# Weight transfers of three units into a ring of five places, in place of two units into seven

**Trace summary.** One profiled execution on the slowest core, in us unless ns is written; L12 is line 12 of the kernel. 1 busy time (PEld: TensorE's weight loads), 2 busy tenths in 40 slices (PEclk: granted clock), 3 DMA queues, 4 the chain that ended last, 5 costly groups with the idle time before them and its releaser, 6 DMA issues.

```text
span 640.6 us, 10019 instructions; the slowest of 8 cores (638.7 to 641.5 us)
## 1 busy us (share of the span) xinstructions
PE 586.3 (92%) x4178; PEld 355.0 (55%) x4178; DVE 162.8 (25%) x325; ACT 164.2 (26%) x382; POOL 23.6 (4%) x31
## 2 busy tenths in 40 slices
PE   3778999999999999999999999999999999966685
PEld 2225677676676756555566566666666567411132
DVE  2031231322221246221692440000233510211001
ACT  1111454333442431222111311123265222000020
POOL 1000300000000000000000000000010000000000
PEclk9979999999999999999999999999999999999988
DMA  8999999999999999999999999999999999999994
GB/s 254 337 335 337 335 333 339 330 329 334 339 326 331 332 340 333 337 338 332 343 330 335 339 333 338 331 337 338 313 330 339 339 339 342 324 330 336 341 337 160
DMA packets 29965, 210.12 MB, mean 328 GB/s; under 512 B 3297, under 2 KB 3937, under 8 KB 4833
## 3 DMA queue, kind: packets, MB, share of 16 engines
q1 hardware_dynamic: 29922, 209.50, 97.7%
HBM read 208.96 MB, written 0.52 MB: 327 GB/s over the span
## 4 chain that ended last, share of the span: by engine, by line
PE 72%; DMA 21%; DVE 4%; ACT 1%; issue 1%; DVEq 0%; SPq 0%; ACTq 0%
PE ps L1047 27%; DMA raw<-stream 20%; PE ps L1204 7%; PE ps L1067 6%; PE ps L1183 5%; PE ps L1129 4%; PE ps L1184 3%; PE ps L1185 3%; PE ps L1131 3%; PE ps L1130 3%; PE ps L1081 2%; DMA ik_raw<-ikw 2%; PE ps L1095 2%; PE ps L1178 1%; PE ps L1135 1%; PE ps L1125 1%
## 5 line engine op out<-in xcount | busy, mean ns | idle before, releaser
L1047 PE MATMUL ps<-raw,own 128*64 128x512 f32 x832 | 201.9, 613 | 5.9 <-DMA raw<-stream 4.6
L1047 PEld LDWEIGHTS ps<-raw,own 128*64 128x64 f32 x832 | 54.7, 139 | 92.4 <-issue 80.4
L869 ACT ACTIVATE ut<-ps,cst 128x512 f32<-128x512 f32 (+1 forms) x48 | 29.6, 616 | 141.0 <-PE ps L1178 115.7
L1496 DVE SCALAR_TENSOR_TENSOR tr<-ps,cst,tr 128x384 fp32r<-128x384 f32 (+1 forms) x48 | 27.5, 573 | 136.2 <-ACT tr L852 136.2
L1067 PEld LDWEIGHTS ps<-raw,q 128*64 128x64 f32 x768 | 43.2, 137 | 23.7 <-issue 22.9
L1067 PE MATMUL ps<-raw,q 128*64 128x128 f32 x768 | 51.3, 275 | 3.0 <-DVE tr L1496 1.4
L836 ACT ACTIVATE kz<-ps 128x512 f32<-128x512 f32 (+1 forms) x48 | 25.3, 527 | 105.7 <-PE ps L1067 105.6
L1204 PE MATMUL ps<-raw,ut 128*64 128x128 f32 x768 | 52.3, 279 | 0.0
L1183 PE MATMUL ps<-pt_hi,xh 128*128 128x512 f32 (+1 forms) x128 | 46.2, 361 | 0.7 <-DVE mark L1590 0.7
L1204 PEld LDWEIGHTS ps<-raw,ut 128*64 128x64 f32 x768 | 41.0, 136 | 6.3 <-issue 0.6
L1183 PEld LDWEIGHTS ps<-pt_hi,xh 128*128 128x128 f32 x128 | 24.0, 187 | 32.5 <-issue 29.5
(11 more groups left out here) (208 smaller groups left out, 640.0 us busy)
## 6 DMA issues: line engine op xcount, KB each, us to landing
raw<-stream SPq DMA_DIRECT2D x196, 1024.0 KB, 13.4
raw<-stream SPq DMA_DIRECT2D x3, 512.0 KB, 18.9
ik_raw<-ikw SPq DMA_DIRECT2D x1, 640.0 KB, 11.3
x_again<-own_rows SPq DMA_DIRECT2D x1, 512.0 KB, 7.5
out<-o_rows SPq DMA_DIRECT2D x2, 256.0 KB, 2.1
raw<-stream SPq DMA_DIRECT2D x1, 384.0 KB, 18.3
cst<-consts SPq DMA_DIRECT2D x1, 150.0 KB, 7.9
raw<-stream SPq DMA_DIRECT2D x1, 128.0 KB, 18.1
```

Of the source, the lines that this page charges most:

```text
L869: nc.scalar.activation(dst, src, ACT.Copy, scale=nw[:, col:col + 1]).then_inc(u_ready, 1)
L1047: ins = mm(ps[T * par:T * par + T, GROUP_BANKS[p], :], rows[:, k, :], w[:, GC * par:GC * par + GC], start=k == 0, stop=k == units_of(name) ...
L1496: V.scalar_tensor_tensor(out=lo, in0=ps[:, keys_bank(n), 0 if m == M else P:columns(m)], scalar=nw[:, col:col + 1], in1=hi.bitcast(F32), o ...
```

**Timings so far.**

| what | value |
| --- | --- |
| time, median of 2 runs | 644.35 us (643.49 to 645.21) |
| time of the profiled execution | 643.48 us |
| its span, slowest core | 641.5 us (all cores 638.7 to 641.5) |
| TensorE busy | 586.3 us, 92% of the span on the page |
| DMA queue of the stream | 209.50 MB, 97.7% of 16 DMA engines |
| mean HBM read | 327 GB/s |
| granted TensorE clock, mean by core | 0.989 to 0.996 |
| 1 MB transfers of the stream | 196, 13.4 us from issue to landing (median) |

**Computes.**

```python
def hybrid_layer(x, mem, ...):          # x (1, 512, 2048), mem (1, 256, 2048), float32
    h = rms_norm(x, pre_norm_w)
    z = h @ w_in                        # 2048 x 18512, split in 16 parts
    ...
    y_ret = jax.nn.silu(rg) * head_group_norm(o_ret, ret_gn_w)     # retention, 8 heads of 128
    y_dsa = jax.nn.silu(ag) * o_dsa     # top-128 sparse attention with ALiBi, 8 heads of 128
    y_mem = jax.nn.silu(mg) * memory_cross_attention(mq, mem, mem_norm_w, w_mem_kv)
    merged = (jax.nn.sigmoid(g_ret) * (y_ret @ w_up_ret)           # each w_up 1024 x 2048
              + jax.nn.sigmoid(g_dsa) * (y_dsa @ w_up_dsa)
              + jax.nn.sigmoid(g_mem) * (y_mem @ w_up_mem))
    return x + rms_norm(merged @ w_o, post_norm_w)                 # w_o 2048 x 2048
```

**Change tried.** The stream has the same units and bytes. Each transfer now takes three units (1.5 MB, one row of 12 KB for each partition), and the ring has five places, 15 units in place of 14. Unit 0 is fetched by itself, and the last six units are cut as shown. Four KB more of SBUF go to the ring; in exchange tile 1 of the turned tiles lies in the room of `rkx`, and memory tile 1 in another. The planner gets the new grouping and two other constants, and so deals units and steps in another order.

```diff
@@ -74,8 +74,8 @@
 PT_AT = {0: 0, 1: 512, 3: 896, 2: 1024}
 PT_ROUNDS = ((0,), (1, 3), (2,))
-PAIRS = 7
-WOVEN = 3
+TRIPLES = 5
+WOVEN = 2
 LAG, TILES = 3, 5
...
@@ -85,7 +85,7 @@
 MEMORY_COST = {"T": 0.3, "S": 0.45, "S2": 0.4, "U": 0.9}
 READING = {"xt": 2.3, "mt": 2.1, "PT": 2.1, "ik": 1.2, "idx": 1.1, "turn": 1.3, "spread": 2.0, "spare": 1.3, "iw": 0.6,
            "iw2": 0.6, "score": 2.0}
-PROJECTION_COST, UNIT_US, FIRST_LANDED, SHORTEST_FETCH = 0.875, 1.55, 10.7, 7.0
+PROJECTION_COST, UNIT_US, FIRST_LANDED, SHORTEST_FETCH = 0.875, 1.54, 10.7, 8.0
 COPIED, SPLIT_UP, GROUP_READ = 1.1, 2.2, 1.3
 MEM_FILLS, KEPT_BACK = 7, 4
 TURN_AFTER, NORM_AFTER = 3, 5
...
@@ -160,13 +160,13 @@
     def unit(*what):
         nonlocal clock, pe, kz_at
         u = len(units)
-        if u % 2:
-            landed.append(landed[-1])
-        elif u < 2 * PAIRS:
+        if u % 3:
+            landed.append(landed[-1] if u > 1 else FIRST_LANDED + UNIT_US)
+        elif u < 3 * TRIPLES:
             landed.append(FIRST_LANDED + UNIT_US * u)
         else:
-            free = max(used[u - 2 * PAIRS], used[u - 2 * PAIRS + 1])
-            landed.append(max(landed[-1] + 2 * UNIT_US, free + SHORTEST_FETCH))
+            free = max(used[u - 3 * TRIPLES:u - 3 * TRIPLES + 3])
+            landed.append(max(landed[-1] + 3 * UNIT_US, free + SHORTEST_FETCH))
         if what[0] in KEPT:
             unit_at[what] = u
             used.append(pe)
...
@@ -419,13 +419,14 @@
 WEIGHT = [sum(w[0] not in KEPT for w in UNITS[:u]) for u in range(len(UNITS) + 1)]
 SPLIT = [sum(w[0] in KEPT for w in UNITS[:u]) for u in range(len(UNITS) + 1)]
 UNIT_OF = {what: u for u, what in enumerate(UNITS)}
+ALONE = (0,) + tuple(range(len(UNITS) - 4, len(UNITS) - 1))
 MISC_AT = {it: m for m, it in enumerate(it for it in SCHEDULE if it[0] in IN_ORDER)}
 def raw_slot(u):
-    return u // 2 % PAIRS, u // 2 // PAIRS
+    return u // 3 % TRIPLES, u // 3 // TRIPLES
 GROUPS = list(dict.fromkeys(w[:2] for w in UNITS if w[0] in GROUP_COL))
...
@@ -499,7 +500,7 @@
         def sem(name):
             return ctx.enter_context(nc.semaphore(name))
-        raw, _ = place("raw", [P, PAIRS, 2, UNIT])
+        raw, _ = place("raw", [P, TRIPLES, 3, UNIT])
         own, _ = place("own", [P, KT, T])
         zs, _ = place("zs", [P, GC])
...
@@ -528,7 +529,7 @@
                 pt_whole[m], _ = place(f"pt_whole{m}", [P, P], at=at + 4 * PT_AT[BLOCKS - 1])
         pw, _ = place("pw", [P, SPAN])
         bias, at_bias = place("bias", [P, SPAN])
-        rkx, _ = place("rkx", [P, SPAN])
+        rkx, at_rkx = place("rkx", [P, SPAN])
         rmem, _ = place("rmem", [P, MEM])
         q0, at_q0 = place("q0", [P, 8, T])
         q1, at_q1 = place("q1", [P, 8, T])
...
@@ -555,10 +556,11 @@
         root, _ = place("root", [P, 4])
         x_sums, _ = place("x_sums", [P, BLOCKS, KT // 2])
         m_sums, _ = place("m_sums", [P, 2, KT // 2])
-        tile_at = [room(4096) for _ in range(3)] + [at_sq + 4096, at_pta]
+        tile_at = [room(4096), at_rkx, room(4096), at_sq + 4096, at_pta]
         tiles = [place(f"tile{n}", [P, 2, SPLIT_COLS], F32R, at=at)[0] for n, at in enumerate(tile_at)]
         whole = [place(f"whole{n}", [P, 2, P], at=at + 8 * SPLIT_COLS)[0] for n, at in enumerate(tile_at)]
-        mem_tiles = [place(f"mem_tile{n}", [P, 2, SEQ], F32R, at=at)[0] for n, at in enumerate(tile_at[:3])]
+        mem_tiles = [place(f"mem_tile{n}", [P, 2, SEQ], F32R, at=at)[0]
+                     for n, at in enumerate((tile_at[0], at_ptr + 6144, tile_at[2]))]
         twice, ident, nw = cst[:, 0:P], cst[:, P + 4:2 * P + 4], cst[:, 2 * P + 4:]
         pos, pos_t, logg, nslope = [cst[:, P + n:P + n + 1] for n in range(4)]
...
@@ -593,10 +595,10 @@
         y_of = {"um": y_mem, "ur": y_ret, "ud": y_dsa}
         q_of = {R: q1, A: q0, M: q1}
-        raw_in = [sem(f"raw_in{i}") for i in range(PAIRS)]
+        raw_in = [sem(f"raw_in{i}") for i in range(TRIPLES)]
+        alone_in = {u: sem(f"alone_in{u}") for u in ALONE}
         small_in, ik_in, post_in, stored = sem("small_in"), sem("ik_in"), sem("post_in"), sem("stored")
         last_in, half_done, root_ready = [sem("last_in0"), sem("last_in1")], sem("half_done"), sem("root_ready")
-        early_in = sem("early_in")
         own_turned, own_sum, post_full, post_ready = (sem("own_turned"), sem("own_sum"), sem("post_full"),
                                                       sem("post_ready"))
         hi_ready, lo_dve, lo_pool, used = sem("hi_ready"), sem("lo_dve"), sem("lo_pool"), sem("used")
...
@@ -697,9 +699,9 @@
         @block.sync
         def _(sp):
-            def pair(v):
-                slot = v % PAIRS
-                for before in (2 * (v - PAIRS), 2 * (v - PAIRS) + 1):
+            def triple(v):
+                slot = v % TRIPLES
+                for before in range(3 * (v - TRIPLES), 3 * (v - TRIPLES) + 3):
                     if before < 0:
                         continue
...
@@ -710,32 +712,39 @@
                         sp.wait_ge(misc_full, last_turn(before))
                     else:
                         sp.wait_ge(used, WEIGHT[before] + 1)
-                if v == len(UNITS) // 2 - 2:
-
-                    sp.dma_start(raw[:, slot, 0, :], stream[v // WOVEN, :, v % WOVEN, 0, :]).then_inc(early_in, 16)
-                    sp.dma_start(raw[:, slot, 1, :], stream[v // WOVEN, :, v % WOVEN, 1, :]).then_inc(raw_in[slot], 16)
+                src = stream[v // WOVEN, :, v % WOVEN]
+                if v == 0:
+
+                    sp.dma_start(raw[:, slot, 0, :], src[:, 0, :]).then_inc(alone_in[0], 16)
+                    sp.dma_start(raw[:, slot, 1:3, :], src[:, 1:3, :]).then_inc(raw_in[slot], 16)
                     return
-                if v == len(UNITS) // 2 - 1:
-
-                    sp.dma_start(raw[:, slot, 0, :], stream[v // WOVEN, :, v % WOVEN, 0, :]).then_inc(raw_in[slot], 16)
+                if v == len(UNITS) // 3 - 2:
+
+                    sp.dma_start(raw[:, slot, 0:2, :], src[:, 0:2, :]).then_inc(raw_in[slot], 16)
+                    sp.dma_start(raw[:, slot, 2, :], src[:, 2, :]).then_inc(alone_in[3 * v + 2], 16)
+                    return
+                if v == len(UNITS) // 3 - 1:
+
+                    for k in range(2):
+                        sp.dma_start(raw[:, slot, k, :], src[:, k, :]).then_inc(alone_in[3 * v + k], 16)
                     for half in range(2):
-                        sp.dma_start(last_columns(raw[:, slot, 1, :], half),
-                                     last_columns(stream[v // WOVEN, :, v % WOVEN, 1, :], half)).then_inc(last_in[half], 16)
+                        sp.dma_start(last_columns(raw[:, slot, 2, :], half),
+                                     last_columns(src[:, 2, :], half)).then_inc(last_in[half], 16)
                     return
-                sp.dma_start(raw[:, slot, :, :], stream[v // WOVEN, :, v % WOVEN]).then_inc(raw_in[slot], 16)
-
-            pair(0)
+                sp.dma_start(raw[:, slot, :, :], src).then_inc(raw_in[slot], 16)
+
+            triple(0)
             sp.dma_start(x_again[:, :, :], own_rows).then_inc(small_in, 16)
             sp.dma_start(cst[:, :], consts).then_inc(small_in, 16)
-            for v in range(1, PAIRS):
-                if v > 2:
-
-                    sp.wait_ge(raw_in[v - 3], 16)
-                pair(v)
+            for v in range(1, TRIPLES):
+                if v > 1:
+
+                    sp.wait_ge(raw_in[v - 2], 16)
+                triple(v)
             sp.dma_start(ik_raw[:, :, :], ikw).then_inc(ik_in, 16)
-            for v in range(PAIRS, len(UNITS) // 2):
-                pair(v)
-                if ("out", 0, 0) in UNITS[2 * v:2 * v + 2]:
+            for v in range(TRIPLES, len(UNITS) // 3):
+                triple(v)
+                if ("out", 0, 0) in UNITS[3 * v:3 * v + 3]:
                     sp.wait_ge(u_full, 48)
                     sp.dma_start(post_row[:, :], post_w).then_inc(post_in, 16)
...
@@ -987,8 +996,8 @@
                 if u == len(UNITS) - 1:
                     return
-                if u == len(UNITS) - 4:
-                    pe.wait_ge(early_in, 16)
+                if u in ALONE:
+                    pe.wait_ge(alone_in[u], 16)
                     return
                 slot, uses = raw_slot(u)
                 pe.wait_ge(raw_in[slot], 16 * (uses + 1))
...
@@ -1802,7 +1811,7 @@
     x, mem = inputs["x"][0], inputs["mem"][0]
     w_in, w_kv, w_o = inputs["w_in"][0], inputs["w_mem_kv"][0], inputs["w_o"][0]
     up = {"um": inputs["w_up_mem"][0], "ur": inputs["w_up_ret"][0], "ud": inputs["w_up_dsa"][0]}
-    stream = np.empty((len(UNITS) // 2 // WOVEN, P, WOVEN, 2, UNIT), np.float32)
+    stream = np.empty((len(UNITS) // 3 // WOVEN, P, WOVEN, 3, UNIT), np.float32)
     for u, (what, i, *k) in enumerate(UNITS):
         if what in KEPT:
```

(4 more changed lines are left out.)

**Outcome.** Change in run time: +3.1%.

The change makes the kernel slower. The ratio of the times after to those before is 1.0313, with a 95% interval of 1.0287 to 1.0338 (medians 664.39 us after, 643.73 before). The profiled execution took 664.7 us against 643.48 before; the spans of its cores run from 651.8 to 662.9 us, where before they lay within 3 us of each other.

What follows compares the result with a forecast made beforehand. The prediction took the DMA transfers to bound the kernel: 644.35 us less 3.6 us for a faster stream gives about 640.7 us. It predicted 640.8 us, 8 times in 10 between 635 and 646.

Steps and rivals of the forecast that it cites:

- the stream sets the end: Whole kernel: DMA engines busy 0.99 to 1.00 from 15 to 600 us, so the change is worth its effect on stream rate.
- longer rows would be 0.6% faster: Stream, 600 us: rows of 12 KB instead of 8 KB gain 0.6% in rate, 3.6 us less.
- the ring of 15 units in threes would keep as much in flight as 14 in twos: Ring of the stream: 15 units freed in threes keep about as much in flight as 14 freed in twos; no time added.
- TensorE has only 5 us free from 60 to 500 us: From 60 to 500 us: TensorE would hold back a much faster stream; 5% more rate would give about 628 us.
- The way that was named for the slower side: Three units held until all are used, queue dry now and then, half a microsecond more waiting for larger transfers: 648 us.
- the start and the moved tiles cost nothing at the end: Before 60 us: 0.5 MB more goes ahead, about 1.6 us, absorbed by TensorE's slack; the turned tile's new room costs no time.

**Why the prediction was wrong.**

The prediction was 640.8 us, a little faster, from a gain in the rate of the stream. Measured were 3.1% more (1.0287 to 1.0338), 664.7 us in the profiled execution.

- That the stream sets the end, and that the change is worth what it does to the rate of the stream: right. On the slowest core the kernel lost 11 to 17 GB/s in every long stretch and became 3.1% slower, with the same bytes and nearly the same TensorE work (584.1 us busy before, 590.2 after). This rate fell for two reasons, though: the transfers took longer, and the queue ran dry.
- That longer rows would be 0.6% faster, 3.6 us less: wrong, and the main step that failed. The forecast took two stretches of 3 us near the end of the kernel before, 273 and 335 GB/s with rows of 4 KB or less, as a sign that the length hardly matters. Such short stretches can't tell: with rows of 8 KB, stretches of 3 us on the same core range from 276 to 369 GB/s (the lowest and the highest of the 203 from 15 to 624 us are below). The long ones can: the kernel before with rows of 4 KB ran at 318 to 320 GB/s and took 4.3% longer. Read by itself, without any consumer, the stream came at 329 and 342 GB/s in rows of 8 KB and at 320 and 322 in rows of 12 KB.

```profile
405.00:408.00 3.00, 3.00 (x25) 2.31 (x23) 0.00 (x0) 0.45 (x1) 0.00 (x0) 1.00 0.99 369
543.00:546.00 3.00, 3.00 (x30) 2.09 (x27) 0.00 (x0) 0.48 (x1) 0.00 (x0) 1.00 0.98 276
```

- **The slower fetch is the main cause of the measured outcome, and the empty queue comes close behind it.** On the slowest core the DMA queue needed 638.4 us of transfers for the same 209.5 MB, against 626.7 before: about 11.6 of the 21.4 us by which the span of the slowest core grew. Averaged over the cores it is 8.8 us, beside 8.1 us more of empty queue, which the next two steps account for. The slower fetch belongs to rows of 12 KB that lie 24 KB apart: read alone with 3 MB in flight they came at 316 GB/s on one core where rows of 8 KB came at 333, and without the gap between them they ran at 337 GB/s, as fast as rows of 8 KB.
- That the ring of 15 units in threes would keep as much in flight as 14 in twos: wrong. The engines had nothing to move for 24.5 us against 14.8. The grouping alone, put into the kernel before with its rows of 8 KB, cost 1.2% (1.0% to 1.4%), with the DMA share at 0.93 from 100 to 150 us. In the changed kernel SyncE waited up to 11.7 us for the last turning of a part of x, which holds a place of three; before, it was 8.4 us.
- The order of the units had no term at all. In the old ring the new order cost about 0.1%, within the spread (one time of 639.31 us against 637.62 to 639.38). In the new ring it costs 1.1% (ratio 1.0313 with it, 1.0198 without, taken at different times). A reason would be that a queue that ran dry could be made good at 340 GB/s, and not by a stream that is slower and freed more coarsely; that is argued from the rates and not shown by a run.
- That TensorE has only 5 us free from 60 to 500 us: right, and it cut the other way. Its waits for the stream there rose from 1.2 to 16.0 us.
- The way that was named for the slower side, a queue that runs dry and half a microsecond more of waiting, was there, but was priced at 3.7 us (648 us). The grouping alone made 7.5 us of it, 650.07 us on a chip where the kernel before took 642.59. What was missing was the slower fetch beside it.
- That the start and the moved tiles cost nothing at the end: not contradicted. TensorE's first wait rose from 10.7 to 11.4 us, where 1.6 us were allowed for. A run with the tiles alone moved was not made; a kernel with the moved tiles, the old order, rows of 4 KB and places of one unit took 667.65 us, no more than the 670.40 us of the kernel before with rows of 4 KB.

The shares don't simply add. With the changed ring and rows, but the order of the kernel before, 2.0% were left. The cores of that kernel spent on average 10.0 us more on transfers, and 2.2 us more with an empty queue, than those of a kernel with the old ring and rows in the new order, on the same chip at the same time. The other kernel has empty stretches of its own from the new order, so the 2.2 us are not all that the grouping takes. Some empty time may also be hidden behind the slower stream; no run shows that.

The section "Latency and other measured facts" of the Trainium skill's page "DMA: Bandwidth & Descriptors" says that in copies of tiles between HBM tensors the distance in memory between the rows of the partitions, at large powers of two, can decide the rate, and advises to pad the distance by a few KiB or to lay tiles out contiguously. Its own figures are for distances of 512 KiB and more; that the layout matters, and that rows of 12 KB are fetched best without a gap, agrees with 316 against 337 GB/s here at 24 KB and none. Rows of 8 KB had no such loss (333 against 337 GB/s). The same page's section "Rules for kernel authors" advises to coalesce many small transfers into a large one. From 512 KB to 1 MB this case agrees (4.3% slower with the smaller ones); from 1 to 1.5 MB it shows a loss, with longer spread rows.

**What to carry to other kernels.**

When a kernel lives from one stream, measure how the stream is fetched by itself, in a kernel without a consumer, before changing the ring around it: row length and distance between rows moved the rate here between 316 and 341 GB/s on one core of one run. Read the rate of a new row length from a long stretch or not at all. And make the unit in which buffers land and are freed no coarser than it must be: a longer hold by one slow reader stops all that shares its place, and the DMA share of a short stretch shows it where the mean hides it.

**What the runs showed of the hardware that was not expected.**

- Rows of 8 KB were fetched at 329 GB/s in the first phase of one run, with 6 MB in flight, and at 342 GB/s in a later phase with 3 MB, on the same core. A later run on another chip had 333 GB/s with 3 MB in its first phase for the same layout. So the gain may belong to the phase or its place in the stream and not to what is in flight.
- Rows of 4 KB, 4,096 bytes out of each 24 KB, took the engines longer for each byte than rows of 8 KB: 320 against 334 GB/s in the same kernel on two occasions, and 320 to 329 against 329 to 334 in one run without a consumer, with the engines at 0.99 to 1.00. A DMA share near 1.00 says that the engines hold work, not that they move bytes at their best rate.
- The rate of rows of 12 KB depends on what lies between them: 316, 329 and 337 GB/s on one core with 24 KB from row to row, with 48 KB, and without a gap (307 to 320, 311 to 334 and 333 to 340 over the cores).
- From one occasion to another the same kernel took 638.71 to 643.73 us, on one chip 638.71 and a while later 642.75. With rows of 8 KB its ring was fed at 332 to 338 GB/s from 15 to 60 us on one occasion, and at 341 to 344 on another with only the order of its units changed.
